# A two-layer diffusion trunk on 8 cores: which engine issues layer 0's stores, the order of its first group, and an earlier first output product of layer 1

**Trace summary.** How to read it: one execution, slowest core, us unless ns; L and a number is a source line. 1 busy time by engine, 2 the same in 40 slices (tenths; PEclk the granted TensorE clock), 3 DMA queues, 4 the chain that set the end, 5 groups by cost and what they waited for, 6 DMA issues and landing times.

```text
span 1301.6 us, 29617 instructions; the slowest of 8 cores (1286.8 to 1301.6 us)
## 1 busy us (share of the span) xinstructions
PE 1172.0 (90%) x9560; PEld 592.2 (45%) x9560; DVE 772.4 (59%) x1444; ACT 621.5 (48%) x828; POOL 415.1 (32%) x513
## 2 busy tenths in 40 slices
PE   2569889999999797589999999999999999999985
PEld 0334345544445356234544445454444544454442
DVE  0124355654345336456777777777777777777763
ACT  1022231322321136035766667676666667676672
POOL 1112143532354210023333423333343433334321
PEclk9989889999999999799999999999999999999997
DMA  9994332416784876500221212121121212112001
GB/s 245 261 224 133 127 110 90 138 41 227 221 279 104 173 178 207 179 21 3 68 70 37 86 52 85 38 76 62 50 72 53 86 36 87 52 52 70 18 34 49
DMA packets 61507, 136.52 MB, mean 105 GB/s; under 512 B 6064, under 2 KB 40240, under 8 KB 55472
## 3 DMA queue, kind: packets, MB, share of 16 engines
q1 hardware_dynamic: 59344, 123.06, 29.9%
q0 software_dynamic: 2016, 11.57, 5.2%
HBM read 112.62 MB, written 33.55 MB: 112 GB/s over the span
## 4 chain that ended last, share of the span: by engine, by line
PE 78%; DMA 8%; DVE 4%; issue 4%; SPq 3%; POOL 2%; ACT 2%; DVEq 0%; POOLq 0%; ACTq 0%
PE p L715 21%; PE p L488 11%; PE p L773 9%; PE p L702 9%; PE p L739 6%; PE p L759 6%; PE p L480 5%; PE p L688 4%; DMA xb_scratch<-s_xbo 4%; DMA s_awst<-ada_w 2%; PE p L501 1%; PE p L455 1%; DMA yT_scratch<-s_ya 1%; DMA s_yTg<-yT_scratch 1%; PE p L464 1%
## 5 line engine op out<-in xcount | busy, mean ns | idle before, releaser
L903 ACT ACTIVATE s_PT<-p 128x1024 bf16<-128x1024 f32 x316 | 310.4, 1026 | 86.4 <-PE p L739 84.8
L715 PE MATMUL p<-s_winc,s_hTl 128*128 128x512 bf16 x1280 | 299.9, 382 | 1.8 <-DVE s_hTl L1141 1.8
L488 PE MATMUL p<-s_hT,s_win 128*128 128x512 bf16 x768 | 181.9, 387 | 12.4 <-ACT s_xbo L798 11.2
L715 PEld LDWEIGHTS p<-s_winc,s_hTl 128*128 128x128 bf16 x1280 | 120.4, 98 | 146.0 <-issue 19.7
L480 PE MATMUL p<-s_win,s_hT 128*128 128x512 bf16 x512 | 125.0, 396 | 17.1 <-DVE s_hT L949 8.6
L1343 POOL TENSOR_TENSOR s_og<-s_on,s_sgl 128x512 bf16<-128x512 f32 x64 | 105.6, 1651 | 61.9 <-DVE s_on L1203 58.6
L773 PE MATMUL p<-s_wo,s_ogT 128*128 128x512 bf16 x512 | 123.9, 387 | 1.4 <-ACT s_ogT L909 1.4
L702 PE MATMUL p<-s_wout,s_yTg 128*128 128x512 bf16 x496 | 118.4, 381 | 6.5 <-DMA s_yTg<-yT_scratch 6.5
L488 PEld LDWEIGHTS p<-s_hT,s_win 128*128 128x128 bf16 x768 | 74.7, 99 | 103.9 <-issue 25.5
L1182 DVE TENSOR_TENSOR s_PT<-s_PT,s_maskb 128x1024 bf16<-128x1024 bf16 x124 | 115.8, 934 | 0.9 <-ACT s_PT L903 0.7
L1332 POOL TENSOR_TENSOR s_qr<-s_ra,s_rb 128x512 bf16<-128x512 f32 x64 | 81.2, 1268 | 74.2 <-DVE s_rb L1161 74.2
(11 more groups left out here) (164 smaller groups left out, 1754.1 us busy)
## 6 DMA issues: line engine op xcount, KB each, us to landing
s_xt<-x SPq DMA_DIRECT2D x32, 512.0 KB, 9.9
s_x1t<-x SPq DMA_DIRECT2D x32, 512.0 KB, 3.5
out<-s_x1t SPq DMA_DIRECT2D x32, 512.0 KB, 2.7
s_awst<-ada_w SPq DMA_DIRECT2D x12, 1024.0 KB, 13.0
s_awstl<-ada_w SPq DMA_DIRECT2D x12, 1024.0 KB, 6.9
s_yTg<-yT_scratch SPq DMA_DIRECT2D x15, 512.0 KB, 4.7
s_win<-w_in_ab POOLq DMA_DIRECT2D x5, 1024.0 KB, 19.9
s_winc<-w_in_c POOLq DMA_DIRECT2D x5, 1024.0 KB, 23.7
```

The lines of the kernel that those rows point to most:

```text
L488: i = e.matmul(out=P.f[z][:, 0:nt], lhsT=win[:, blk, k, c * 128:(c + 1) * 128], rhs=h[:, k, :], start=k == 0, stop=k == 7)
L715: i = e.matmul(out=P.f[z][:], lhsT=hT1[k % 2][:, kk, :], rhs=winc[:, blk, kk, :], start=kk == 0, stop=kk == 7)
L903: e.activation(out=PT[i % NP][:], in_=ap(P.f[z], 0, [[1, 1024]]), func=AF.Exp, scale=0.125).then_inc(P.free[z], 1)
```

**Starting point.**

| what | value |
|---|---|
| time, median of 3 | 1309.25 us |
| profiled execution: its own time, its span | 1303.41 us, 1301.6 us |
| spans of the 8 cores | 1286.8 to 1301.6 us |
| TensorE busy | 1172.0 us, 90% of the span |
| VectorE, ScalarE, GpSimd busy | 59%, 48%, 32% |
| TensorE in 0 to 600 us, in 600 to 1300 us | 490.7 us, 681.3 us |
| granted TensorE clock, mean of the slowest core | 0.968 |

**Task.**

```python
for layer in range(2):                        # x: (8, 4096, 1024), ctx: (8, 256, 1024)
    shift, scale, gate = split(silu(c) @ ada_w[layer] + ada_b[layer])      # and the same of c_ctx
    h = rms_norm(x, norm_g[layer]) * (1 + scale) + shift
    if layer == 0:
        u, v, g_a, x_b, g_b = split(h @ w_in_ab)                           # 5 blocks of 512 columns
        v = layer_norm(v, v_g) in chunks of 128 tokens
        y_a = u * (spatial_w-mix of v over the chunk + spatial_b) * silu(g_a)
        y_b = real(fft2(x_b over 4096 tokens and 128 channels of a group)) * silu(g_b)
        y = concat(y_a, y_b) @ w_out_ab
        ctx = ctx + gate_c * (the same mixer of ctx)
    else:
        q, k, v, g = split(h @ w_in_c); rotary on q, k
        o = softmax over [sink, 256 context keys, latent keys within +-128]
        y = (o * silu(g)) @ w_out_c
    x = x + gate * y
return rms_norm(x, final_g)
```

**Change tried.** ScalarE issues the stores of x_b and silu(g_b) itself, right behind the operation that wrote them, on its own DMA queue. In group 0 the norms and transposes for group 1 move behind `gb`; the context's norms come earlier in `part1`, its loads and the gate weights' loads later; GpSimd's first weight load and the x loads of tile 4 on wait for other transfers; the stretches of the list over which side work is dealt are shifted. The y_a rows of tiles 0 and 1 are loaded into a buffer of their own (`ya0`, where the second `hTl` buffer lies) before the Fourier mixing. In layer 1 the output products of tiles 0 and 1 (on TensorE) and their additions (on VectorE) are put ahead of everything else.

```diff
--- before.py
+++ after.py
@@ -306,6 +306,7 @@
     b = Map(nc, xd_at, 4096)
     krd = [b.t("krd%d" % i, [128, 256], BF16) for i in range(2)]
     ropeT = [b.t("ropeT%d" % i, [128, 128]) for i in range(3)]
+    ya0 = Map(nc, hTl_at + 2048, 2048).t("ya0", [128, 4, 256], BF16)
     b = rk.again()
     ogT = [b.t("ogT%d" % i, [128, 8, 128], BF16) for i in range(2)]
     qr = [b.t("qr%d" % i, [128, D], BF16) for i in range(2)]
@@ -323,16 +324,18 @@
     def steps_1():
 
 
-        ctx = [("cnorm", 0), ("cnorm", 1), ("cturn", 0), ("cturn", 1), ("cxb", 0), ("cxb", 1), ("cv", 0), ("cv", 1)]
+        ctx = [("cturn", 0), ("cturn", 1), ("cxb", 0), ("cxb", 1), ("cv", 0), ("cv", 1)]
         ctx += [("cgb", g) for g in range(4)]
         for h in range(4):
             ctx += [("cga", h), ("cu", h), ("cmix", h), ("cz", h)]
         ctx += [("cf", g) for g in range(4)]
-        gates = [("adal", (0, cb)) for cb in (8, 9, 10, 11)]
+        gates = [("adal", (0, cb)) for cb in (8, 9, 10, 11)] + [("cxl", 0), ("cxl", 1)]
         part1 = [("ada", (0, cb)) for cb in (8, 9, 10, 11)]
         part1 += [("gx", (0, 0)), ("gx", (0, 1)), ("gc", (0, 0)), ("gc", (0, 1)), ("wol", 0), ("wol", 1)]
+        part1 += [("cnorm", 0), ("cnorm", 1)]
         for k in range(8):
-            part1 += ctx[4 * k:4 * k + 2] + [("wo", k)] + ctx[4 * k + 2:4 * k + 4] + ([("wol", k + 2)] if k < 6 else [])
+            part1 += ctx[4 * k:4 * k + 4] + [("wo", k)] + ([("wol", k + 2)] if k < 6 else [])
+        part1 += ctx[32:]
         for j in range(2):
             part1 += [("co", (j, 0)), ("co", (j, 1)), ("cfin", j)]
         part1 += [("adal", (1, ADA1[0])), ("adal", (1, ADA1[1]))]
@@ -348,15 +351,17 @@
         main = []
         for m in range(8):
             for j in range(4):
-                main += [("xb", 4 * m + j)] + ([("norm", 4 * m + 4 + j)] if m < 7 else [])
+                main += [("xb", 4 * m + j)] + ([("norm", 4 * m + 4 + j)] if 0 < m < 7 else [])
             for j in range(4):
                 main += [("v", 4 * m + j), ("gb", (m, j))]
             for h in range(4):
-                main += [("ga", (m, h)), ("u", (m, h))] + ([("turn", (m + 1, h))] if m < 7 else [])
+                main += [("norm", 4 + j) for j in (2 * h, 2 * h + 1)] if m == 0 and h < 2 else []
+                main += [("ga", (m, h)), ("u", (m, h))] + ([("turn", (m + 1, h))] if 0 < m < 7 else [])
+                main += [("turn", (1, j)) for j in (2 * h - 4, 2 * h - 3)] if m == 0 and h >= 2 else []
                 main += [("mix", (m, h - 1))] if h else []
             main.append(("mix", (m, 3)))
         out, at = [("norm", t) for t in range(4)] + [("turn", (0, h)) for h in range(4)], 0
-        for part, lo, hi in ((gates, 24, 25), (part1, 40, 140), (part2, 142, 206), (part3, 206, 210), (part4, 232, 246)):
+        for part, lo, hi in ((gates, 25, 31), (part1, 40, 132), (part2, 134, 196), (part3, 196, 200), (part4, 232, 246)):
             out += main[at:lo]
             for i in range(lo, hi):
                 out.append(main[i])
@@ -387,7 +392,9 @@
     def rounds(table):
 
         last = max(lag for _, lag in table)
-        return [(w, r - lag) for r in range(NT + last) for w, lag in table if 0 <= r - lag < NT]
+        out = [(w, r - lag) for r in range(NT + last) for w, lag in table if 0 <= r - lag < NT]
+        early = [s_ for s_ in out if s_[0][:2] == "op" and s_[1] < 2]
+        return sorted(early, key=lambda s_: (s_[1], s_[0])) + [s_ for s_ in out if s_ not in early]
 
     S1, S2 = steps_1(), steps_2()
 
@@ -698,7 +705,8 @@
                     e.wait_ge(*C.at("yh", 3))
                 z = take_z(("op", k, cb))
                 for kk in range(8):
-                    y_ = yh[:, kk - 4, k * 128:(k + 1) * 128] if k < 2 and kk >= 4 else yTg[k // 2 % 2][:, kk, k % 2 * 128:(k % 2 + 1) * 128]
+                    y_ = (yh[:, kk - 4, k * 128:(k + 1) * 128] if k < 2 and kk >= 4 else
+                          ya0[:, kk, k * 128:(k + 1) * 128] if k < 2 else yTg[k // 2 % 2][:, kk, k % 2 * 128:(k % 2 + 1) * 128])
                     i = e.matmul(out=P.f[z][:], lhsT=y_,
                                  rhs=wout[:, kk, cb * 512:(cb + 1) * 512], start=kk == 0, stop=kk == 7)
                 i.then_inc(P.full[z], 1)
@@ -796,11 +804,15 @@
                     e.wait_ge(*C.at("stx", k - 3))
                 e.wait_ge(*P.filled((w, k)))
                 e.copy(out=xbo[k % 3][:], in_=P.f[z][:]).then_inc(P.free[z], 1)
+                e.wait_ge(*P.emptied((w, k)))
+                e.dma_start(out=d_xb.ap()[k * 128:(k + 1) * 128, :], in_=xbo[k % 3][:]).then_inc(*C.landed("stx", k, k % 3))
             elif w == "gb":
                 i = 4 * k[0] + k[1]
                 if i >= 3:
                     e.wait_ge(*C.at("sts", i - 3))
                 silu((w,) + k, sgo[i % 3], 512)
+                e.wait_ge(*P.emptied((w,) + k))
+                e.dma_start(out=d_sgb.ap()[:, k[1], k[0] * 512:(k[0] + 1) * 512], in_=sgo[i % 3][:]).then_inc(*C.landed("sts", i, i % 3))
             elif w in ("ga", "cga"):
                 i = sga_of[w, k]
                 if i >= 2:
@@ -980,8 +992,10 @@
         n_v = 0
         for w, k in S1:
             if w == "norm":
-                if k > 4 and k % 4 > 0:
+                if 4 < k < 8 or k > 8 and k % 4 > 0:
                     norm(k - 1)
+                if k == 7:
+                    norm(7)
             elif w == "turn":
                 m, kp = k
                 if m >= 2:
@@ -989,7 +1003,7 @@
                 turned((w,) + k, 0, 0, hT[m % 2], (2 * kp, 2 * kp + 1), 512)
             elif w == "v":
                 m, j = k // 4, k % 4
-                if j == 0 and m < 7:
+                if j == 0 and 0 < m < 7:
                     norm(4 * m + 7)
                 if k >= 2:
                     e.wait_ge(*P.emptied(("v", k - 2)))
@@ -1235,13 +1249,13 @@
             o = e.memset(adab[i][:], 0.0)
         o.then_inc(*C.done("zero", 0))
         e.wait_ge(*C.at("zero", 0))
-        e.wait_ge(*C.at("aw", (0, 3)))
+        e.wait_ge(*C.at("aw", (0, 5)))
         e.dma_start(out=ap(win, 3 * 4096, [[1, 4096]]), in_=d_win0.ap()[:, 3 * 4096:4 * 4096]).then_inc(*C.landed("wl", 3, 3))
         for w, k in S1:
             if w == "norm":
                 rstd("rstd", k, ss[k % 4], "sq")
                 if k == 3:
-                    e.wait_ge(*C.at("aw", (0, 6)))
+                    e.wait_ge(*C.at("aw", (0, 7)))
                     for blk in WIN0[1:]:
                         e.dma_start(out=ap(win, blk * 4096, [[1, 4096]]), in_=d_win0.ap()[:, blk * 4096:(blk + 1) * 4096]
                                     ).then_inc(*C.landed("wl", blk, blk))
@@ -1379,8 +1393,6 @@
         for cb in range(4, 8):
             e.wait_ge(*P.filled(("ada", 0, cb - 4)))
             ada_load(0, cb)
-        for j in range(2):
-            e.dma_start(out=cxt[j][:], in_=d_ctx.ap()[j * 128:(j + 1) * 128, :]).then_inc(*C.landed("cxl", j, j))
         for w, k in S1:
             if (w, k) == ("gb", (7, 3)):
                 for j in range(29, 32):
@@ -1392,19 +1404,16 @@
                         e.dma_start(out=ap(XR[jc], 0, [[1, 4096]], 64 * r2, 64),
                                     in_=bass.AP(d_xb, (32 * r2 + 8 * jc) * 512, [[64 * 512, 64], [1, 4096]])).then_inc(*C.landed("xrl", jc, jc))
             if w == "norm" and k < NT - 4:
+                if k == 0:
+                    e.wait_ge(*C.at("wl", 4))
                 e.wait_ge(*C.at("xn", k))
                 x_load(k + 4)
-            elif w == "xb":
-                e.wait_ge(*P.emptied((w, k)))
-                e.dma_start(out=d_xb.ap()[k * 128:(k + 1) * 128, :], in_=xbo[k % 3][:]).then_inc(*C.landed("stx", k, k % 3))
-            elif w == "gb":
-                i = 4 * k[0] + k[1]
-                e.wait_ge(*P.emptied((w,) + k))
-                e.dma_start(out=d_sgb.ap()[:, k[1], k[0] * 512:(k[0] + 1) * 512], in_=sgo[i % 3][:]).then_inc(*C.landed("sts", i, i % 3))
             elif w == "mix":
                 i = 4 * k[0] + k[1]
                 e.wait_ge(*C.at("ym", (w, k)))
                 e.dma_start(out=d_yT.ap()[:, k[1], k[0] * 512:(k[0] + 1) * 512], in_=ya[i % 3][:]).then_inc(*C.landed("sty", i, i % 3))
+            elif w == "cxl":
+                e.dma_start(out=cxt[k][:], in_=d_ctx.ap()[k * 128:(k + 1) * 128, :]).then_inc(*C.landed("cxl", k, k))
             elif w == "adal":
                 l, cb = k
                 s_ = slot_of(l, cb)
@@ -1441,6 +1450,7 @@
         e.wait_ge(*P.filled(("dkT", 1)))
         for k in range(3):
             rope_load(k)
+        e.dma_start(out=ya0[:], in_=d_yT.ap()[:, 0:4, 0:256]).then_inc(*C.landed("yl", 0, 0))
         for g in range(4):
             if g < 3:
                 for i in range(4):
@@ -1455,10 +1465,6 @@
                 e.dma_start(out=fg[:], in_=bass.AP(d_fg, 0, [[0, 128], [1, D]])).then_inc(*C.landed("consl", 0, 0))
```

(4 more changed lines are left out.)

**Forecast.** The prediction took TensorE as the limit, busy 97% of the time after 600 us. Gains of 12 + 3 + 5 + 2 + 1 + 1 = 24 us, less 4 us, gave 1289 us, range 1277 to 1302.

**After the run.** Faster: a run takes 1.1% less time than it did.

The changed kernel took 1293.22 us (median of 4 runs, 1289.07 to 1298.73) where the kernel before took 1308.17 us beside it: a ratio of 0.9886, 95% interval 0.984 to 0.9932, so about 15 us less. The profiled execution's slowest core spans 1287.5 us instead of 1301.6 us, and it is core 5 both times.

What follows compares the result with a forecast made beforehand.

Steps and rivals of the forecast that it cites:

- The start: Starts of groups 0 and 1, layer 0: stores on their own queue and norms moved away return 12 of 19 us.
- The premise: Whole kernel: TensorE is the limit, so delay removed before layer 1 gets going reaches the end nearly whole.
- The deduction of 4 us: Taken off the summed gains: 4 us for store issue time on ScalarE (about 0.6 us each) and denser side work.
- The context's norm: TensorE's 3.9 us wait for the norm of the context: done earlier, it returns 3 us.
- The passage: Into layer 1: early y_a rows return 5 us, tile 1's product in the hole 2 us, faster clock recovery 1 us.
- a quicker restart: First four products of layer 1: the clock recovers sooner (1.86 against 1.03 us), returning 1 us.
- Group 7's stop: Store of 12.99 us at 437 us, beside the winc load: its 5.9 us stop mostly stays, returning 1 us.

**Why the prediction was right in the sum and wrong in its parts.**

The forecast was 1289 us (range 1277 to 1302) and the kernel took 1293.2 us. Direction and size were right, but the 15 us come from other places than the forecast had them, and that the sum came out well is in part luck: a term of 12 us was lost and one of 1 us measured 7.4.

**What made the kernel faster** are two things late in the program, seen in the medians of the eight cores. The last of the eight token groups of layer 0, group 7, takes 40.7 us instead of 48.1, since ScalarE no longer stops for a buffer whose store is late, and the passage from the Fourier mixing into layer 1 saves another 5.5 us up to the first output product and 2.3 us behind it. Group 7 itself starts 0.3 us later than before, so this is all of the 14.9 us. A kernel with only the stores moved to ScalarE and the layer 1 part added took 1294.4 us; its ratio to the kernel before is within 0.12% of the full change's.

**The start (forecast 12 us at groups 0 and 1): 2.5 us, another gain, and then both lost.** Group 1 did start 8.7 us earlier. But 6.2 of those were there before the first projection, from letting the modulation's weights load ahead of the input weights, which the forecast didn't count (those two waits alone moved the first projection by 5.6 us). Only 2.5 us came in group 0, where the forecast had seen most of its 12: the stops of 5.35 and 2.65 us for x_b's buffer and for the normalized v are gone on core 5, but the norms and transposes moved behind them bring stops of 1.70, 2.75 and 3.21 us, so that TensorE waits 8.9 us there instead of 9.1. What was won is that no product behind a stop takes 3.57 us instead of 1.89 any more.

**The premise that what is removed before layer 1 reaches the end nearly whole: it failed here.** None of the 8.7 us was left at group 7. At group 3 core 5 was still 11.9 us ahead (222.71 against 234.61 us). (At group 4 the median core is level, at 277.2 us, but the changed kernel has done more of its side work by then.) What took the lead is a new wait: with the side work dealt over fewer steps, TensorE wants layer 1's first modulation weights 7 us (four products) after the context's last output product; their load waits for the context's norm (done at 286.7 us), goes out at 287.9 us and lands 9.24 us later, so TensorE waits 10.95 us, and 7.8 to 12.4 us on the eight cores. With the old stretches alone put back there are eight products in between, the wait for the load is at most 0.6 us on any core, group 7 starts 9.3 us ahead of the kernel before, and the kernel took 1285.3 us. So the premise holds as long as no transfer behind the removed delay was just in time. The deduction of 4 us for issue time and "side work dealt more densely" named the right thing but less than half of its size: groups 1 to 6 last 315.8 us in the changed kernel and 305.4 us with the old stretches.

**Why a queue of its own does so little in group 0.** The forecast took the 17.55 us landing of the first x_b store for the price of standing behind x loads. In part it was: with the stores alone moved, the store landed in 12.9 us instead of 17.6 (medians of the cores). But group 1 started only 0.8 us earlier, as ScalarE's next stop was a norm whose x tile took 32.49 us to arrive. With everything but the stores moved it started 3.3 us earlier; with both 8.7 us.

**The context's norm (forecast 3 us): wrong.** TensorE waited 3.7 us for it instead of 3.9. It was moved in the list, but it still stands right ahead of its transposes.

**The passage (forecast 5 + 2 + 1 us): right but for the clock.** With this part alone in the kernel before, the first output product came 6.9 us earlier and the hole behind it shrank from 4.73 to 2.33 us; 5.5 + 2.3 us are seen in the full change. The 1 us for a quicker restart did not come: the first four products took 1.87 us where they had taken 1.86.

**Group 7's stop (forecast 1 us): wrong by the most, 7.4 us.** The forecast read the store's 12.99 us landing, beside the load of layer 1's input weights, as the cost, and expected the stop to stay. The landing did stay: moved alone to ScalarE, the same store took 12.58 us. But the store had also been issued 5.1 us after its data was ready, since SyncE works through its list in order and stood at a wait for y_a; that part is not in the landing time, and it was most of the 5.86 us by which TensorE stopped (0.39 us with the stores alone moved). With only that changed group 7 took 41.0 us. Loading layer 1's input weights 13 us earlier relative to group 7 shortens the group as well, to 40.8 us with the stores still on SyncE, as the same store then lands in 1.8 us. Either alone is enough, and the full change has both.

"DMA: Bandwidth & Descriptors" of the Trainium skill says in "Issuing engines are not separate DMA queues" that transfers started by different engines run on the same 16 DMA engines, and that starting them on several engines only saves the time the sequencer takes to initiate them. On the landing in group 7 this case's traces agree (12.99 against 12.58 us); what the second queue saved there was the time behind another transfer's wait, 5.1 us, where issuing took 0.33 us. In group 0, where x loads stood ahead on SyncE's queue, they do not: issued from ScalarE the first store landed in 12.9 us instead of 17.6, and in the changed kernel in 12.4 us, where it took 22.4 us with the stores put back on SyncE. There the measurement decides.

**What to carry to other kernels.**

Split a slow store into the time from its data to its issue and the time from its issue to its landing, by comparing the end of the operation that wrote the data with the start of the DMA instruction. The first depends on which engine's list the store stands in (5.1 against 0.08 us in group 7). The second depended on it only where other transfers stood ahead on the same queue (17.6 against 12.9 us in group 0, 12.99 against 12.58 us in group 7). Removed delay is only a loan until the next load that was just in time: follow a milestone from stage to stage, and where side work is dealt over a schedule, count the products between asking for data and using it, and not the positions in the list. A gain at the very start is worth a check of the first stop behind it: the 5.6 us of the earlier modulation weights, alone, were lost within 60 us. And work moved out of one hole can open others: compare the waiting of the whole stage, not the one wait.

**What the runs showed of the hardware.**

ScalarE's issue of a 128 KB store took 0.33 us, and not the about 0.6 us that the forecast had counted; SyncE's issues of the same stores took 0.32 to 0.47 us at group 7. In the kernel before, SyncE's issues of the four 1 MB loads between 18 and 36 us held it for 1.1 to 3.7 us each, where the same loads took 0.33 to 0.45 us around 115 us. From 46 to 56 us the issues of four x tiles of 512 KB took 0.33 us each again, though the tiles took 18 to 32 us to land, so many loads under way do not by themselves hold the issuing engine; what did before is not shown. ScalarE's store issues between 63 and 91 us in the changed kernel, with the DMA engines 93% busy, stayed at 0.33 us.

The landing of a 128 KB store went by what the DMA engines and its own queue carried (core 5): 1.8 us with the engines 63% busy meanwhile, 12.58 us from ScalarE and 12.99 us from SyncE in group 7 with the engines 96% busy or more, and in group 0, with the engines full both times, 13.2 us from ScalarE against 17.55 us from SyncE behind x loads.
